# Hybrid decoder step: the last V row split between two engines, and the final normalisation cut into quarters and halves

**Profiler page.** How to read it: one execution, slowest core, us unless ns; L and a number is a source line. 1 busy time by engine, 2 the same in 40 slices (tenths; PEclk the granted TensorE clock), 3 DMA queues, 4 the chain that set the end, 5 groups by cost and what they waited for, 6 DMA issues and landing times.

```text
span 2460.4 us, 25387 instructions
## 1 busy us (share of the span) xinstructions
PE 1869.5 (76%) x9197; PEld 1290.5 (52%) x9197; DVE 1605.4 (65%) x2021; ACT 610.1 (25%) x875; POOL 952.2 (39%) x761
## 2 busy tenths in 40 slices
PE   7999999999999998996875556665555445665654
PEld 6999888889889888985542222222222112122221
DVE  4544454555545545448677888779888887688775
ACT  5433554555545544321010000100010010010000
POOL 0000211111111111025566665655756666567563
PEclk9999999999999999998987777777877678987687
DMA  6666776776777766759999999999999999999997
GB/s 179 172 172 165 209 220 191 229 218 196 211 209 199 227 203 182 202 183 405 393 415 422 422 421 422 422 421 422 395 422 422 421 422 421 421 417 409 422 422 308
DMA packets 424231, 777.20 MB, mean 316 GB/s; under 512 B 14040, under 2 KB 344144, under 8 KB 355464
## 3 DMA queue, kind: packets, MB, share of 16 engines
q0 software_dynamic: 89168, 597.86, 59.4%
q1 hardware_dynamic: 333792, 175.71, 26.2%
q10 hardware_dynamic: 1168, 2.18, 0.2%
HBM read 754.51 MB, written 21.25 MB: 315 GB/s over the span
## 4 chain that ended last, share of the span: by engine, by line
DMA 30%; PE 18%; POOL 6%; DVE 5%; issue 2%; another core or an unknown queue 0%; ACT 0%; ACTq 0%; POOLq 0%; DVEq 0%
DMA ring<-in_expert_v,idx_all 28%; PE bank L1657 10%; POOL ring L657 6%; PE bank L1634 2%; PE bank L1489 1%; PE bank L1490 1%; DVE ring L1305 1%; PE bank L1491 1%; DVE x_tok L1323 1%; DMA ring<-in_expert_u,idx_all 1%; DMA ring<-in_expert_v,idx_s 1%; PE bank L1614 0%; DVE key_u L1234 0%; DVE val L1231 0%
## 5 line engine op out<-in xcount | busy, mean ns | idle before, releaser
L1657 PE MATMUL bank<-ring,diag 128*128 128x512 f32 x1000 | 677.7, 841 | 486.6 <-DMA ring<-in_expert_v,idx_all 425.1
L1305 DVE CUSTOM_DVE_ANT_0 ring<-ring,xn_tok 128x2048 f32<-128x2048 f32 x256 | 583.6, 2290 | 236.7 <-DMA ring<-in_expert_u,idx_all 229.5
L1657 PEld LDWEIGHTS bank<-ring,diag 128*128 128x128 f32 x1000 | 261.6, 274 | 895.5 <-issue 824.6
L1489 PE MATMUL bank<-act_hi,w_hi 128*128 128x264 f32 x2320 | 674.2, 291 | 17.5 <-DVE act_lo L1191 8.0
L1490 PE MATMUL bank<-act_lo,w_hi 128*128 128x264 f32 x2320 | 661.0, 285 | 0.0
L1491 PE MATMUL bank<-act_hi,w_lo 128*128 128x264 f32 x2320 | 660.1, 285 | 0.0
L998 DVE TENSOR_TENSOR w_lo<-raw,w_hi 128x2048 fp32r<-128x2048 f32 x145 | 332.7, 2294 | 422.0 <-ACT w_hi L685 421.7
L657 POOL DMA_INDIRECT ring<-in_expert_u,idx_all x256 | 434.0, 1695 | 309.0 <-DVE g_all L1299 134.2
L657 POOL DMA_INDIRECT ring<-in_expert_v,idx_all x256 | 378.8, 1480 | 296.6 <-PE bank L1657 232.0
L1489 PEld LDWEIGHTS bank<-act_hi,w_hi 128*128 128x128 f32 x2320 | 440.4, 190 | 74.5 <-issue 62.8
L1490 PEld LDWEIGHTS bank<-act_lo,w_hi 128*128 128x128 f32 x2320 | 441.1, 190 | 0.0
(11 more groups left out here) (231 smaller groups left out, 1211.1 us busy)
## 6 DMA issues: line engine op xcount, KB each, us to landing
raw<-in_w_in SPq DMA_DIRECT2D x129, 1024.0 KB, 6.4
s_ring<-in_state_gla POOLq DMA_DIRECT2D x64, 256.0 KB, 5.4
out<-s_ring POOLq DMA_DIRECT2D x64, 256.0 KB, 5.5
raw<-in_w_out SPq DMA_DIRECT2D x16, 1024.0 KB, 6.0
raw<-in_w_query SPq DMA_DIRECT2D x9, 1024.0 KB, 28.7
v_row<-v_samples POOLq DMA_DIRECT2D x32, 256.0 KB, 5.1
xslot<-in_w_query SPq DMA_DIRECT2D x7, 1024.0 KB, 11.8
ring<-in_expert_u,idx_all POOLq DMA_INDIRECT x256, 14.5
```

Of the source, the lines that this page charges most:

```text
L1305: v.tensor_tensor_reduce(ring[k][:], ring[k][:], xn_tok[:, b // PH, :], 1.0, 0.0, ALU.mult, ALU.add, w_all[:, b * TOPK + s:b * TOPK + s + ...
L1489: mm(out, hi_, act_hi[:, k, :], start=(k == 0), stop=False)
L1657: ins = mm(bank[sum_bank(t) + j][:], diag[nth % N_DIAG][:], ring[k][:, j * 512:(j + 1) * 512], start=first, stop=final)
```

**Old kernel.**

| what | value |
| --- | --- |
| time, median of 3 runs (lowest to highest) | 2466.62 us (2466.61 to 2468.17) |
| time of the profiled execution | 2461.95 us |
| its span in the trace | 2460.4 us |
| busy over the span: PE, DVE, ACT, POOL | 76%, 65%, 25%, 39% |
| bytes moved by DMA | 777.20 MB, mean 316 GB/s |
| last 25 of 40 slices (about 61 us each) | DMA engines 9 tenths busy or more, but for the last slice |

**Computes.**

```python
def rmsnorm(x, g):
    xf = x.astype(jnp.float32)
    xf = xf * lax.rsqrt(jnp.mean(xf * xf, axis=-1, keepdims=True) + EPS)
    return (xf * g.astype(jnp.float32)).astype(x.dtype)

    # peer(): 8 heads x 16 experts for each token
    def one_block(args):
        xb, ib, gb = args
        u = jnp.take(expert_u, ib, axis=0)
        a = jnp.einsum('thkd,td->thk', u, xb)
        w = gb * jax.nn.gelu(a, approximate=False)
        vg = jnp.take(expert_v, ib, axis=0)
        return jnp.einsum('thk,thkd->td', w, vg)

    # layer() ends with
    x = x + peer(rmsnorm(x, norm2_g), w_query, sub_keys, expert_u, expert_v)
    # reference() ends with
    y_prompt = rmsnorm(xp, norm_f_g)
    y_sample = rmsnorm(xs, norm_f_g)
```

**Modification.** In the last block TensorE is given row 14 as well. The last row, 15, is shared: VectorE adds its columns 0 to 1535, TensorE the columns 1536 to 2047, into the fourth PSUM bank; for it ScalarE makes one more diagonal. The last tile's squares are taken by quarters of 512 columns, each behind its own add, into four partial sums that VectorE reduces. A Sqrt on a spare column stands ahead of these squares, so that its table is loaded there. The scaling and the store of the last tile are each done in two halves of 1024 columns.

```diff
+        part_ss = sb("part_ss", [P, 4])
+        last_ss = sb("last_ss", [P, 1])
...
-            return s % 2 == 0 if g < N_BLK - 1 else s % 3 == 0 and s < 15
+            return s % 2 == 0 if g < N_BLK - 1 else s in (0, 3, 6, 9, 12, 14)
+
+        LAST, CUT = (N_BLK - 1, TOPK - 1), 1536
...
             for nth, t in enumerate(ORDER):
+                if t == 1:
+                    break
                 sp.wait_ge(y_ready, nth + 1)
...
-            sp.wait_ge(y_out, 48)
+            for half in range(2):
+                part = slice(half * (D // 2), (half + 1) * (D // 2))
+                sp.wait_ge(y_ready, 3 + half)
+                sp.dma_start(y_prompt.rearrange("b (t p) d -> p (b t) d", p=P)[:, 1, part], y_tok[:, 1, part]).then_inc(y_out, 16)
+            sp.wait_ge(y_out, 64)
...
-                    if not on_pe(b - 1, s):
+                    if not on_pe(b - 1, s) and (b - 1, s) != LAST:
                         continue
...
-            y_norm(1)
+            a.activation(last_ss[:], rstd[:, 1:2], ACT.Sqrt)
+            for j in range(4):
+                part = slice(j * 512, (j + 1) * 512)
+                act.wait_ge(y_sum, 8 + j + 1)
+                a.activation(xn_tok[:, 1, part], y_tok[:, 1, part], ACT.Square,
+                             accum_out=part_ss[:, j:j + 1]).then_inc(y_ss, 1)
+            act.wait_ge(y_mean, 3)
+            a.activation(root[:, 1:2], mean_sq[:, 1:2], ACT.Sqrt).then_inc(y_root, 1)
...
-                v.scalar_tensor_tensor(out=y_tok[:, t, :], in0=ring[k][:], scalar=w_all[:, b * TOPK + s:b * TOPK + s + 1],
-                                       in1=y_tok[:, t, :], op0=ALU.mult, op1=ALU.add).then_inc(dve_used, 1)
+                mine = slice(0, D if (b, s) != LAST else CUT)
+                v.scalar_tensor_tensor(out=y_tok[:, t, mine], in0=ring[k][:, mine], scalar=w_all[:, b * TOPK + s:b * TOPK + s + 1],
+                                       in1=y_tok[:, t, mine], op0=ALU.mult, op1=ALU.add).then_inc(dve_used, 1)
...
                 for j in range(4):
+                    if t == 1 and j == CUT // 512:
+                        dve.wait_ge(sum_ready, 4)
...
-            y_mean_of(1)
-            y_scale(1)
+            dve.wait_ge(y_ss, 6)
+            chained(v.tensor_reduce(last_ss[:], part_ss[:], AX_X, ALU.add))
+            v.tensor_scalar(mean_sq[:, 1:2], last_ss[:], 1.0 / D, EPS, ALU.mult, ALU.add).then_inc(y_mean, 1)
+            dve.wait_ge(y_root, 3)
+            v.reciprocal(rstd[:, 1:2], root[:, 1:2]).then_inc(y_rstd, 1)
+            dve.wait_ge(y_rstd, 3)
+            for half in range(2):
+                part = slice(half * (D // 2), (half + 1) * (D // 2))
+                v.scalar_tensor_tensor(out=y_tok[:, 1, part], in0=y_tok[:, 1, part], scalar=rstd[:, 1:2],
+                                       in1=gf_row[:, part], op0=ALU.mult, op1=ALU.mult).then_inc(y_ready, 1)
...
+                    stop = final and (b != LAST[0] or j < CUT // 512)
                     ins = mm(bank[sum_bank(t) + j][:], diag[nth % N_DIAG][:], ring[k][:, j * 512:(j + 1) * 512],
-                             start=first, stop=final)
+                             start=first, stop=stop)
+                ins.then_inc(pe_used, 1)
+
+            def weigh_rest(nth):
+
+                k = ring_slot(V_, *LAST)
+                pe.wait_ge(diag_ready, nth + 1)
+                pe.wait_ge(ring_in[k], landed(V_, *LAST))
+                for j in range(CUT // 512, 4):
+                    ins = mm(bank[sum_bank(1) + j][:], diag[nth % N_DIAG][:], ring[k][:, j * 512:(j + 1) * 512],
+                             start=False, stop=True)
                 ins.then_inc(pe_used, 1)
...
+                    if (b - 1, s) == LAST:
+                        weigh_rest(nth)
+                        pe.wait_ge(pe_used, n_by["pe"] + 1)
+                        pe.sem_inc(sum_ready, 1)
```

**Effect.** Run time stayed within half a per cent, down by 0.14%.

| | before | after |
| --- | --- | --- |
| time, median of 20 runs (lowest to highest) | 2466.78 us (2465.60 to 2472.28) | 2463.74 us (2460.82 to 2466.17) |
| ratio of the times, with its 95% interval | | 0.9986 (0.9980 to 0.9993) |
| span of the profiled execution | 2460.4 us | 2464.2 us |
| last landing of a V row, in that trace | 2444.98 us | 2452.46 us |
| from there to the end of the span | 15.42 us | 11.74 us |

The kernel became faster by 3.04 us of 2466.78, which is 0.12% by the medians and 0.14% by the ratio. The spans of the two profiled executions alone would say the opposite, 3.8 us slower. They are one execution each, and the fourth row of the table shows why they can't be compared as wholes: the last V row landed 7.5 us later in the trace of after. What the change can do begins with that landing, and from there to the end the stretch is 3.68 us shorter.

The account below looks back on a forecast made before the run. The gather was taken to set the pace until 2445 us, then one serial path; scaling about 2.4 us earlier plus about 1.2 us off the store summed to 3.5 us, forecasting 2463.1 us, range 2460.4 to 2466.0.

Parts of the forecast that it names:

- That the gather is not touched: Before the last V row lands: the gather sets the pace until 2445 us, and the change makes no landing earlier.
- The shorter last product: Last row's product on VectorE, over three quarters of the columns: 1.76 us instead of 2.35, so 0.6 us less.
- The squares by quarters: ScalarE behind the adds: 0.7 us per quarter, ending near 2450.5 us, 1.5 us earlier including the product's 0.6.
- The table load: Between the last tile's squares and its scaling: the load goes off the serial path, saving 1.28 us.
- the new reduce with its handover: VectorE behind the last tile's squares: adding up the partial sums was to cost about 0.4 us.
- the slow case: End of kernel: Square and Sqrt each load a table again, 1.28 us each; with half clock and later landing, about 2469 us.
- The halves: Final scaling and store: scaling still 2.4 us, second store with half the bytes, about 1.2 us less of 4.3.
- TensorE at half clock on row 14: Row before the last: 6.57 us instead of 3.67, ending near 2449 us and losing 1.5 to 2 us of gain.

**Why the prediction was right, and where its steps were off.**

The forecast was 2463.1 us, a real gain but below 0.2%; the kernel took 2463.74 us, 0.64 us above that. The main cause of the gain is a shorter chain behind the last landing of the gather, through overlap and an earlier table load: from the landing to the end of the span it took 15.42 us before and 11.74 us after, 3.68 us less, where the forecast summed 3.5. The runs put the parts at 1.06 us for the squares by quarters, 1.00 us for the halves of scaling and store, 0.89 us for the table load ahead (each by undoing it alone), and 0.54 us for the sharing of the last row (alone, 14.88 against 15.42 us, and undone as well, 12.28 against 11.74 us). They add up to 3.49 us. The 0.19 us left over are accounted for by the reduce of the four partial sums, 0.20 us, whose cost is taken off in two of these numbers: undoing the squares takes it away, and undoing the table load hides it beside the load. The median time moved by 3.04 us. Its interval, 0.2 to 0.07% below before, holds 3.68 us (0.15%) too. That the forecast's sum came so near is in part luck, as errors of opposite sign met in it: product and squares together gave 1.76 us for 1.5, the halves 1.00 us for 1.2.

Step by step:

- *That the gather is not touched* held: from the last GELU to the last landing it was 40.16 us before, 40.13 after, and within 40.11 to 40.16 in all seven traces. With the division of rows changed alone the kernel took 2466.96 us against 2466.97 before, so that part by itself bought nothing that timing can show. Moving row 14 to TensorE only turned VectorE's work into waiting: it had been done with that row 0.4 us before the last one landed, and now idles 2.84 us there.
- *The shorter last product* was put at 0.6 us and measured 0.54 us.
- *The squares by quarters* were put at 0.7 us each and were to end 1.5 us earlier, counted from the landing and with the shorter product; they came every 0.61 to 0.63 us and ended 1.76 us earlier (5.24 us behind the landing for 7.00). The step that was mis-sized is the read of the accumulator. It was charged whole to each quarter, but of its 0.19 us only about 0.09 passes before the next square starts: the square that began at 2455.13 was read from 2455.67 on, and the next began at 2455.76. So the squares nearly keep the adds' pace of 0.60 us: the first starts 0.03 us behind the end of its add, the last 0.10 us behind the end of its own. The Trainium skill, "ScalarE: Activation LUTs", "What ACT_TABLE_LOAD costs", gives an instruction with immediate scale and bias 186 ns plus 0.833 ns for each column; for 512 columns that is an estimated 0.61 us, and the trace's 0.61 agrees.
- *The table load* was taken off at its full 1.28 us, and the new reduce with its handover charged 0.4 us, 0.88 us net. With the table load alone put back behind the squares the stretch grew by 0.89 us, so the net held, but by luck in its terms: a load that is not ahead starts straight behind the squares, at 2456.22 us, and hides reduce and mean. With the load ahead the reduce costs 0.20 us, half of what was charged (2457.72 to 2457.92), and the mean, which the forecast left out and which ran beside the load before, costs 0.18 us on the chain (to 2458.10). Squares behind the Sqrt asked for no second load, so the slow case in which Square and Sqrt each ask for one did not come. The same section of the Trainium skill gives a load 1283 ns, with which the trace's 1.28 us agrees, and a drain of about 1380 ns for each change of set, which the chain here does not show: in the kernel before, the read of the squares ended at 2451.98, the load began at 2452.00 and the root at 2453.29 us.
- *The halves* were put at 1.2 us less for the store, with 2.4 us for the scaling, and gave 1.00 us: two halves of scaling take 2.48 us for one of 2.35, and from the end of the scaling to the end of the span it is 3.18 us for 4.32, 1.14 us less. The reason given, that half the bytes are left to the second store, fits the trace. The bytes of the two stores flow without a gap for about 2.6 us, as those of the one did for 2.5 us, but they begin at 2460.7 us, before the scaling ends at 2461.02 us, and half of them have moved by 2462.0 us. In the kernel before they began 0.8 us behind the end of the scaling.
- *TensorE at half clock on row 14* (6.57 us for a row instead of 3.67) did not occur in the five traces with the shared row. Row 14 ended at least 0.6 us before the adds in all of them. In the trace of the changed kernel the lower level, 1.2 of 2.4 GHz, fell on row 12, just before it: the granted clock was 0.57 of full from 2444.9 to 2448.7 us and 1.00 from 2448.8 to 2453.7 us. What it would cost on row 14 was not measured.

How far the times carry: each kernel with one part undone measured 2463.4 to 2464.3 us, and their intervals overlap that of the whole change. The sizes of the parts are therefore shown by traces, one for each; the timed runs show the gain of the whole, and that it isn't the division of rows. Behind the landing the traces repeat closely: from the start of the scaling to the end of the span it is 5.65 to 5.68 us in the four with halves, and 6.66 to 6.67 us in the three without. That the spans of the two profiled executions stood the other way round (2460.4 us before, 2464.2 after) comes from the stretch before the last landing. Already at the first GELU, with the same instructions behind them, they were 6.4 us apart. Why that first stretch scatters stays open.

**What to carry to other kernels.**

For a change at the end of a kernel, count time from the last landing: measure from there to the end of the span in each trace. Here a change of 1 us showed plainly that way, where whole runs of one kernel scatter by 5 us. A chain of whole-tile steps on two engines became shorter when the second followed the first by pieces at nearly the same pace (1.06 us here), and the final store ended earlier when its first half started while the second was being made (1.00 us). Taking a row off VectorE ahead of a landing that it waits for anyway bought nothing: the wait grew from 0.41 to 2.84 us. And before a step is taken off the chain, see what ran beside it: the table load of 1.28 us was worth 0.89 us.

**What was not expected of the hardware.**

The read of ScalarE's accumulator, 0.19 us as a record, held the next square up by only about 0.09 us: that square began at 2455.76, where the read of the first had begun at 2455.67. It did not wait for its columns, which VectorE had ready at 2455.70. A table load in program order behind the squares started 0.01 to 0.02 us after the last read, before VectorE had made the operand of the function that it serves (the load at 2456.22, the mean only from 2456.43 on).
